# Moving the convolution tiles' transfers ahead of a weight chunk on SyncE's queue

### Which function is being tuned?

```python
hn = rms_norm(h, mix_norm_g[i])
...
def conformer_conv(h, w_pw1, b_pw1, w_dw, b_dw, ln_g, ln_b, w_pw2, b_pw2):
    u = h @ w_pw1 + b_pw1
    a, gate = jnp.split(u, 2, axis=-1)
    u = a * jax.nn.sigmoid(gate)
    u = lax.conv_general_dilated(
        u, w_dw[:, None, :].astype(u.dtype),
        window_strides=(1,), padding=((CONV_WIDTH - 1, 0),),
        dimension_numbers=("NWC", "WIO", "NWC"),
        feature_group_count=D_MODEL) + b_dw
    u = jax.nn.silu(layer_norm(u, ln_g, ln_b))
    return u @ w_pw2 + b_pw2
```

### Which lines change?

In the loop over chunks, the transfers of tile c-6 are issued ahead of chunk c for every tile, where before this was so for tiles 6 and 7 only (tile 7 stood between chunks 12 and 13 and still does). The new order is: tile 0, chunk 6, tile 1, chunk 7, tile 2, chunk 8, tile 3, chunk 9, tile 4, chunk 10, tile 5, chunk 11, tile 6, chunk 12, tile 7, chunks 13 to 17. No transfer is added or taken away, and no wait changes.

```diff
             for c in range(RING, 3 * RING):
-                if c - RING == KD - 2:
-                    shift(KD - 2)
+                if c - RING < KD:
+                    shift(c - RING)
                 sp.wait_ge(pre_begun, c - RING + 2)
                 sp.dma_start(slot(c), w_stream[c]).then_inc(dense_landed[c % RING], 16)
-                if c - RING < KD - 2:
-                    shift(c - RING)
-                if c - RING == KD - 2:
-                    shift(KD - 1)
```

### Where does the old version spend its time?

How to read it: one execution, slowest core, us unless ns; L and a number is a source line. 1 busy time by engine, 2 the same in 40 slices (tenths; PEclk the granted TensorE clock), 3 DMA queues, 4 the chain that set the end, 5 groups by cost and what they waited for, 6 DMA issues and landing times.

```text
span 2033.8 us, 31638 instructions
## 1 busy us (share of the span) xinstructions
PE 1986.1 (98%) x12238; PEld 1738.0 (85%) x12238; DVE 1494.9 (73%) x1623; ACT 1187.3 (58%) x1264; POOL 58.1 (3%) x105
## 2 busy tenths in 40 slices
PE   8999999999999999999999999999989999999997
PEld 7689999688888888888888888889978879989997
DVE  7766554789989999999899999977484358536652
ACT  4254443778777787777778777773354355325442
POOL 3020000000000000000000000010000000020000
PEclk9999999999999999999999999999999999999999
DMA  6625453399999999999999999974523334445551
GB/s 241 182 104 178 175 196 136 124 359 373 360 372 362 366 371 354 371 365 365 363 366 374 357 372 363 366 272 167 186 84 108 127 116 147 166 145 187 186 183 48
DMA packets 75863, 510.23 MB, mean 251 GB/s; under 512 B 8320, under 2 KB 14464, under 8 KB 14592
## 3 DMA queue, kind: packets, MB, share of 16 engines
q1 hardware_dynamic: 75776, 508.98, 67.4%
HBM read 506.66 MB, written 2.29 MB: 250 GB/s over the span
## 4 chain that ended last, share of the span: by engine, by line
PE 87%; DVE 4%; DMA 3%; issue 2%; ACT 2%; SPq 1%; POOL 0%; ACTq 0%; DVEq 0%; POOLq 0%
PE ps L904 9%; PE ps L908 9%; PE ps L907 9%; PE ps L638 8%; PE ps L641 8%; PE ps L642 8%; PE ps L929 5%; PE ps L933 5%; PE ps L932 5%; PE ps L615 3%; DMA spread<-big 2%; PE ps L1195 2%; PE ps L1198 2%; PE ps L1197 2%; PE ps L1130 1%
## 5 line engine op out<-in xcount | busy, mean ns | idle before, releaser
L1896 DVE TENSOR_TENSOR ring_r<-ring,high 128x2048 fp32r<-128x2048 f32 x227 | 517.6, 2288 | 55.0 <-ACT high L1566 34.0
L1566 ACT ACTIVATE high<-ring 128x2048 fp32r<-128x2048 f32 x224 | 428.8, 1914 | 19.1 <-DMA ring<-w_stream 18.5
L1781 DVE TENSOR_TENSOR ring_r<-ring,high 128x2048 fp32r<-128x2048 f32 x120 | 274.6, 2292 | 128.2 <-ACT high L1379 128.0
L907 PE MATMUL ps<-ring_r,big_r 128*128 128x512 f32 x896 | 349.2, 390 | 0.0
L641 PE MATMUL ps<-scr_r,high 128*128 128x256 f32 (+1 forms) x1200 | 342.7, 286 | 0.0
L1379 ACT ACTIVATE high<-ring 128x2048 fp32r<-128x2048 f32 x120 | 228.2, 1908 | 165.0 <-PE ps L638 93.3
L1896 DVE TENSOR_TENSOR ring_r<-ring,scr_r 128x2048 fp32r<-128x2048 f32 x112 | 256.3, 2288 | 39.6 <-ACT scr_r L1566 39.1
L638 PE MATMUL ps<-sq_r,high 128*128 128x272 f32 (+1 forms) x832 | 238.4, 287 | 5.4 <-DVE scr_r L1788 5.4
L642 PE MATMUL ps<-sq_r,ring_r 128*128 128x272 f32 (+1 forms) x832 | 237.9, 286 | 0.0
L1566 ACT ACTIVATE scr_r<-ring 128x2048 fp32r<-128x2048 f32 x112 | 214.5, 1915 | 22.5 <-DMA ring<-w_stream 22.4
L641 PEld LDWEIGHTS ps<-scr_r,high 128*128 128x128 f32 x1200 | 227.2, 189 | 0.3
(11 more groups left out here) (482 smaller groups left out, 3779.0 us busy)
## 6 DMA issues: line engine op xcount, KB each, us to landing
ring<-w_stream SPq DMA_DIRECT2D x477, 1024.0 KB, 4.8
big<-spread SPq DMA_DIRECT2D x32, 146.0 KB, 2.9
spread<-big SPq DMA_DIRECT2D x8, 151.0 KB, 6.1
h<-h_in SPq DMA_DIRECT2D x1, 1088.0 KB, 5.1
out<-hn SPq DMA_DIRECT2D x1, 1024.0 KB, 4.7
vec<-vec_in SPq DMA_DIRECT2D x1, 576.0 KB, 8.1
```

The costliest lines, as they stand in the source:

```text
L907: pe.matmul(o, x_item_high[:, k, :], w_low[:, cols], start=False, stop=False)
L1566: act.activation(w_high, w, ACT.Copy).then_inc(S["moe_high"], 1)
L1781: dve.tensor_tensor(w_low, blocks_at(c, 0, CH), w_high.bitcast(F32), ALU.subtract).then_inc(S["weights_low"], 1)
L1896: dve.tensor_tensor(w_low, w, w_high.bitcast(F32), ALU.subtract).then_inc(S["moe_low"], 1)
```

### How long did it take before?

| | us |
|---|---|
| median of 3 runs | 2035.84 |
| lowest and highest run | 2034.17, 2044.3 |
| the profiled execution, its own time | 2035.59 |
| its span in the profile | 2033.8 |
| TensorE busy (matmuls) | 1986.1 (98% of the span) |
| VectorE busy, ScalarE busy | 1494.9, 1187.3 |
| DMA transfers in the span | 510.23 MB, mean 251 GB/s |
| granted TensorE clock, mean | 0.994 of full speed |

### What did the forecast say?

The prediction took SyncE's own loop of tile transfers and chunks to bound the convolution stage. Its terms, +3.19 - 2.67 = +0.52 us on the profiled 2035.59, gave 2036.1 us, forecast as no change, with a range of 2033.5 to 2041.0.

### Faster or slower?

About level: a run takes 0.27% more time than it did.

The changed kernel takes 2039.12 us (median of 20 runs, 2033.72 to 2048.25), the kernel before 2034.55 us (20 runs, 2030.04 to 2044.3). The ratio is 1.0027 with a 95% interval of 1.0015 to 1.004: slower by 5.5 us, between 3.1 and 8.1. That is inside the stated range and inside the 0.5% that was called "no change"; but it is a loss that the runs can tell from zero, and the forecast had it at 0.5 us. The profiled execution took 2041.74 us, with a span of 2040.0.

What follows compares the result with a forecast made beforehand.

Steps and rivals of the forecast that it cites:

- The bound: Convolution stage: from 39.8 to 101.0 us the chain of waits is SyncE's own loop, ending when TensorE gets tile 7.
- Tile 0, and tiles 2 to 5, at nothing: SyncE's queue: tile 0 gains nothing, tiles 2 to 5 still have a chunk ahead and land when they did: 0 us.
- The rival by which the loop gets shorter: SyncE's rounds get shorter, so tile 7 goes out once its product is there: -1.8 us, 2033.8; chance 0.08.
- Tile 6, at +3.19 us: SyncE's queue: chunk 11 now precedes tile 6, which lands later by 0.48 + 6.28 - 3.57 = 3.19 us.
- The bound of 4.82: Upper bound on tile 6's delay: 0.48 + 7.91 - 3.57 = 4.82 us, with the slowest landing behind a chunk.
- Tile 7, at +3.19 us: End of SyncE's loop: tile 7 goes out at 93.81, not 90.62, reaching TensorE at 104.21; nothing covers the delay.
- Tile 7's clock, at -2.67 us: TensorE: the low clock falls on tile 6 instead, so tile 7's convolution takes 2.96 us, not 5.63: -2.67 us.
- The square sums, at nothing: TensorE's square sums after tile 7, at clock 0.50 from 109.89 to 113.30: no change, bounds -1.7 and +1.7 us.
- The late chunks, hidden: Chunks 6 to 11 arrive one round later; ScalarE's and VectorE's slack covers it, 0.1 of 1.2 us used at the tightest.
- The sum: Whole kernel: +3.19 - 2.67 = +0.52 us on the profiled 2035.59, that is 2036.1, forecast as no change.
- The case that I gave 0.24: Rival: tile 7 stays at 1.2 GHz and the whole delay shows, 2035.59 + 3.19 = 2038.8, up to 2040.4; chance 0.24.

Runs made afterwards that it cites:

- second profile of the kernel before: The kernel before, unedited, profiled again in a single execution: span 2028.3 us, tile 7's convolution starting at 97.34 us.
- the run with the chunk between out and back: Against the kernel before, SyncE issues the chunk between a tile's transfer out and its transfers back, for tiles 0 to 5: ratio 0.9979, 2033.72 us.

### Why was the prediction right or wrong?

**The bound** was right in the main. SyncE's loop ends the stage, and the 2.25 us by which `pw2` begins later in the first profile are still there 230 us further on (the same matmul starts at 353.91 before and at 356.16 after). It is not the only bound: with quick rounds SyncE waits for a product, as for tile 7 in the second profile of the kernel before. The working had no term for that.

**Tile 0, and tiles 2 to 5, at nothing:** right. Tiles 2 to 5 took 6.06, 7.55, 5.77 and 7.93 us to land in the changed kernel's profile, still with a chunk ahead. With chunk 11 behind tile 6 and everything else as in the change, the ratio is 0.9998. The rival by which the loop gets shorter is out: a tile still has a chunk ahead. One detail was wrong. SyncE does not always go straight from the chunk to the tile: in the changed kernel's profile it waited until 46.32 for tile 2's product.

**Tile 6, at +3.19 us:** right mechanism, wrong size, and the step that failed most. I took 0.48 + 6.28 - 3.57 from one execution. The three profiles of the changed kernel give 6.85, 7.12 and 8.33 us (mean 7.43), those of the kernel before 3.57, 2.76 and 3.09 (mean 3.14): 0.48 + 7.43 - 3.14 = 4.8 us. I had the nearest value of a spread of 5.8 to 7.9 and the slowest of the landings without a chunk. The bound of 4.82 just held, for the mean; the 8.33 us lie outside the 7.91 that I called the most. What varies is the chunk: tile 6 landed 0.4 to 0.5 us after it in all three (chunk 11 at 89.59 and tile 6 at 90.02 in the first).

**Tile 7, at +3.19 us:** the working passed on the whole delay of tile 6. By the profiles, 3.4 of the 4.8 us reach tile 7's transfer out (90.46 before and 93.83 after, on the mean). SyncE's wait for the product covers 0.9 of them, 2.6 in one profile of three, and the rounds ahead of tile 6 happened to be quicker in the changed kernel's three profiles. Tile 7 itself landed 1.1 us slower on the mean (6.55 and not 5.41 us), which the working had at nothing, and which three profiles do not show to be an effect of the change. Together that is the 4.5 us. That the first profile had tile 7 at 104.27, beside the forecast 104.21, was luck: tile 7 went out 1.5 us earlier than forecast (92.30, not 93.81) and took 1.6 us more than the 5.83 to land.

**Tile 7's clock, at -2.67 us:** the mechanism shows in two of the three profiles, where the low clock met tile 6 and tile 7 took 2.96 us. By the Trainium skill ("TensorE: Matmul & The Clock Gate", section "What's actually happening") activity releases the throttle, and those two agree; in the third the clock fell anew at 105.36. What was wrong is the other end of the subtraction. The 5.63 us were the worst of the kernel before; its three profiles give 5.63, 2.96 and 4.37. The tail as a whole gained 0.8 us, not 2.67.

**The square sums, at nothing:** right. They took 5.62 us in one profile of each kernel and 3.93 in the two others, 1.69 us apart, which was the bound.

**The late chunks, hidden:** right. ScalarE, in the changed kernel, starts chunk 7's split when TensorE lets it, and idles as long as before ahead of the sigmoid, beside the earlier trace rows:

```profile
54.02 1.92 ACT L1375 ACTIVATE high<-ring 128x2048 fp32r<-128x2048 f32 x1 [4.69 <-PE ps L634]
59.84 0.49 ACT L1424 ACTIVATE gu<-ps,vec 128x272 f32<-128x272 f32 x1 [3.90 <-PE ps L638]
```

**The sum:** +0.52 forecast, +4.5 - 0.8 = +3.7 by the profiles, +5.5 (3.1 to 8.1) by the runs. So the result lies inside the range, but the forecast of 0.52 us was a tenth of it; what failed is the size of two terms, the +3.19 and the -2.67. The case that I gave 0.24, the whole delay and no help from the clock (2038.8), was nearer to the measured 2039.12 than the one I put first, in part because it was added to one execution of 2035.59, 1.0 us above the median of the 20 runs. (That sum was also misread: 2036.1 lies 0.3 us above the median of 2035.84, not 0.25 below; it is 2035.59 that lies below.) Both single-execution values that I leaned on erred on the same side, toward a small loss. What of the 5.5 us lies beyond 3.7 is within the interval and was not looked for further.

### What carries over to other kernels?

When two kinds of transfer alternate on one queue, moving one kind a place ahead changes nothing in the middle of the row; only the ends change, so count what stands ahead of the last transfer that somebody waits for. Here the cure was to put transfers that nobody needs yet behind it: two chunks behind tile 7 gave 5.5 us against the kernel before. And before a term is taken from a single pair of rows, look at how the same row spreads within the trace and take the middle, on both sides of a subtraction.

### What did the runs show of the hardware?

A 151 KB transfer out that is issued 0.4 to 0.5 us behind a 1 MB chunk on the same queue took 5.4 to 8.3 us in the fourteen profiles (52 cases), and one with no chunk under way 1.9 to 3.7 (30 cases). It is the chunk that it waits for: each of the 52 landed after its chunk, 49 of them by 0.42 to 0.66 us. The Trainium skill ("DMA: Bandwidth & Descriptors", section "Queues, rings and completion order") says that the write which counts up the semaphore lands only after every earlier write of its DMA engine, across its queues. The rows agree; the run with the chunk between out and back shows that the time moves with the chunk (2.5 us out, 5.3 back), and the one transfer behind a chunk on another queue (5.18 us) fits the words on queues. Whether it is that ordering or the engines' being full can't be told from these runs.

Part of the scatter of 14 us between executions is the clock. In the second profile of the changed kernel (span 2041.3) the granted clock was 0.50 for 17.07 us in the middle of the pooling stage; in the third (span 2032.7) the same stretch ran at full clock. The stretches, columns as in the earlier trace rows, first the one, then the other:

```profile
359.63:376.70 17.07, 17.05 (x52) 9.14 (x50) 5.69 (x14) 5.87 (x15) 0.00 (x0) 0.50 0.00 1
```

```profile
359.60:376.70 17.10, 16.41 (x98) 11.54 (x97) 10.35 (x37) 10.78 (x23) 0.20 (x1) 1.00 0.00 1
```

TensorE had short idle gaps ahead of it in both (0.93 and 0.75 us; 0.92 and 0.75 us), so the same program with nearly the same gaps did and did not fall. The same two matmuls, one on each side of the stretch, show what it cost. First the profile in which the clock fell, then the other:

```profile
353.26 1.99 PE L772 MATMUL ps<-hn,h 128*128 128x256 f32 x8 [0.93 <-DVE h L1945]
377.15 0.29 PE L825 MATMUL ps<-ident,big 8*128 8x8 f32 x2 [0.46 <-ACT big L1513]
```

```profile
354.27 1.99 PE L772 MATMUL ps<-hn,h 128*128 128x256 f32 x8 [0.92 <-DVE h L1945]
371.07 0.29 PE L825 MATMUL ps<-ident,big 8*128 8x8 f32 x2 [0.46 <-ACT big L1513]
```

From one to the other are 23.9 us and 16.8 us: the low clock cost 7.1. Four of the fourteen profiles had a stretch of 13.65 or 17.07 us; the first profile of the changed kernel was among them (13.65 us at 0.50 from 1487.76 on), and the first of the kernel before was not. That stretch is most of what the convolution stage leaves open between the two spans. Matched like this, the changed kernel is 3.5 us late ahead of it (1486.37 beside 1482.88) and 7.7 us behind it (1506.08 beside 1498.34), so it cost 4.2 us. A short fall at 1710.74, in the kernel before alone, gave 1.5 back, and 1.2 us had come between 360 and 1480 without one. A difference of a few microseconds in this kernel can't be read from one span.
